# Leaving out the filler matmuls behind the sums of squares of the RMS norms in a two-layer diffusion trunk

**Trace summary.** The page is one execution under the profiler, slowest core; times in us unless marked ns, Lnnn a source line. Parts: engine busy times, 40 slices in busy tenths (PEclk is TensorE's granted clock), DMA queues, the critical chain, the costliest instruction groups (busy, mean ns, idle before and its releaser), DMA issues.

```text
span 1870.5 us, 23637 instructions; the slowest of 8 cores (1851.1 to 1870.5 us)
## 1 busy us (share of the span) xinstructions
PE 1539.3 (82%) x7972; PEld 722.9 (39%) x7972; DVE 499.5 (27%) x854; ACT 691.6 (37%) x1235; POOL 190.1 (10%) x210
## 2 busy tenths in 40 slices
PE   0795875899999786998899999788786899787756
PEld 0343651334444333443344444233221344255544
DVE  0312334342110421224312201543213310352201
ACT  1423347531111353775511113543445511355201
POOL 1000000001111010000011011000000122300111
PEclk9997886899999988558899999899887899899889
DMA  9765460225657586461356577644000499952899
GB/s 186 91 98 123 73 91 0 31 38 69 88 54 76 84 82 113 68 91 23 46 68 79 65 73 100 211 85 68 1 1 0 51 139 126 112 80 30 99 132 112
DMA packets 273203, 147.70 MB, mean 79 GB/s; under 512 B 115776, under 2 KB 262720, under 8 KB 273088
## 3 DMA queue, kind: packets, MB, share of 16 engines
q0 software_dynamic: 256992, 122.11, 54.6%
q1 hardware_dynamic: 16096, 24.07, 4.1%
HBM read 256.73 MB, written 11.53 MB: 143 GB/s over the span
## 4 chain that ended last, share of the span: by engine, by line
PE 67%; DMA 13%; ACT 8%; issue 6%; DVE 5%; SPq 0%; ACTq 0%; DVEq 0%; POOL 0%; POOLq 0%
PE ps L708 43%; PE ps L738 3%; PE ps L833 3%; DMA s_wb<-w_down 3%; PE ps L732 3%; PE ps L913 3%; DMA s_wb<-w_gu 3%; DVE s_td L1150 2%; DMA s_wb<-modw 2%; PE ps L844 2%; PE ps L916 2%; ACT s_sqr L948 2%; PE ps L885 2%; PE ps L856 1%; DMA k0T<-s_stg 1%
## 5 line engine op out<-in xcount | busy, mean ns | idle before, releaser
L708 PE MATMUL ps<-s_hT,s_wb 128*128 128x512 bf16 (+2 forms) x3264 | 663.9, 365 | 37.2 <-DMA s_wb<-w_gu 24.9
L708 PEld LDWEIGHTS ps<-s_hT,s_wb 128*128 128x128 bf16 x3264 | 319.1, 100 | 377.5 <-issue 51.5
L708 PE MATMUL ps<-s_big,s_wb 128*128 128x512 bf16 (+1 forms) x1056 | 218.7, 371 | 20.8 <-DMA s_wb<-w_down 20.6
L973 ACT ACTIVATE s_ta<-ps 128x512 f32<-128x512 f32 (+1 forms) x132 | 74.1, 562 | 364.6 <-PE ps L708 364.5
L732 PE MATMUL ps<-s_sqr,s_ones 128*128 128x512 bf16 (+2 forms) x240 | 99.8, 454 | 113.5 <-ACT s_sqr L948 105.1
L1163 DVE TENSOR_TENSOR s_big<-s_ta,ps 128x512 bf16<-128x512 f32 (+1 forms) x132 | 85.0, 644 | 371.0 <-PE ps L708 357.3
L738 PE MATMUL ps<-s_mask1t,s_ones 128*128 128x512 bf16 x660 | 168.7, 418 | 0.0
L1150 DVE SCALAR_TENSOR_TENSOR s_td<-s_M,s_mpar,s_rstd 128x512 f32<-128x512 f32 (+1 forms) x96 | 67.4, 702 | 377.3 <-ACT s_rstd L956 377.3
L1014 ACT ACTIVATE s_p<-ps 128x512 bf16<-128x512 f32 x224 | 126.3, 596 | 84.1 <-PE ps L856 68.7
L708 PEld LDWEIGHTS ps<-s_big,s_wb 128*128 128x128 bf16 x1056 | 105.7, 101 | 133.3 <-issue 26.8
L1331 POOL DMA_DIRECT2D s_wb<-w_gu x88 | 76.9, 878 | 780.7 <-PE ps L708 757.9
(11 more groups left out here) (118 smaller groups left out, 1150.3 us busy)
## 6 DMA issues: line engine op xcount, KB each, us to landing
s_wb<-w_gu POOLq DMA_DIRECT2D x88, 512.0 KB, 8.7
s_wb<-modw POOLq DMA_DIRECT2D x24, 1024.0 KB, 9.6
s_wb<-w_down POOLq DMA_DIRECT2D x32, 704.0 KB, 8.9
s_wb<-w_out POOLq DMA_DIRECT2D x8, 1024.0 KB, 9.3
s_wb<-w_in POOLq DMA_DIRECT2D x6, 1024.0 KB, 9.9
s_xT<-xp SPq DMA_DIRECT2D x2, 2048.0 KB, 32.7
s_wb<-w_in POOLq DMA_DIRECT2D x8, 512.0 KB, 12.7
s_wb<-w_qkv POOLq DMA_DIRECT2D x4, 1024.0 KB, 15.9
```

Of the source, the lines that this page charges most:

```text
L708: ins = e.matmul(out, a, b, start=i == 0, stop=i == len(pairs) - 1)
L973: e.activation(out=ta_t[:, s.ta % N_TA, 0:s.W], in_=banks[s.bg[0]][:, 0:s.W], func=AF.Silu).then_inc(*act_done.up())
```

**Timings so far.**

| what | value |
|---|---|
| median of 3 runs | 1869.69 us (1867.58 to 2046.34) |
| profiled execution | 1872.19 us, span of the slowest core (core 7) 1870.5 us |
| spans of the 8 cores | 1851.1 to 1870.5 us, mean granted TensorE clock 0.886 to 0.894 |
| TensorE busy | 1539.3 us (82%) |
| VectorE, ScalarE, GpSimd busy | 499.5, 691.6, 190.1 us |
| chain that ended last | TensorE 67%, DMA 13%, ScalarE 8%, issue 6%, VectorE 5%; line 738 (the fillers) 3%, line 732 (the sums) 3% |
| VectorE, norm behind a projection, line 1150 | 702 ns for one chunk |

**Reference program.**

```python
def rms_norm(x, g):
    xf = x.astype(jnp.float32)
    y = xf * lax.rsqrt(jnp.mean(xf * xf, axis=-1, keepdims=True) + EPS)
    return (y * g.astype(jnp.float32)).astype(x.dtype)

def trunk_layer(x, cond, layer, common, mix, ctx_kv):
    mod_w, mod_b, norm_g, w_gu, w_down = common
    m = jax.nn.silu(cond) @ mod_w + mod_b
    sh1, sc1, g1, sh2, sc2, g2 = jnp.split(m[:, None, :], N_MOD, axis=-1)
    h = rms_norm(x, norm_g[0]) * (1 + sc1) + sh1
    if layer % 2 == 0:
        mixed, kv = mixer_conv_diff(h, mix, layer, ctx_kv)   # conv heads and differential attention
    else:
        mixed, kv = mixer_window_gqa(h, mix, ctx_kv)         # windowed grouped-query attention
    x = x + g1 * rms_norm(mixed, norm_g[1])
    h = rms_norm(x, norm_g[2]) * (1 + sc2) + sh2
    gate, up = jnp.split(h @ w_gu, 2, axis=-1)
    f = (jax.nn.silu(gate) * up) @ w_down
    x = x + g2 * rms_norm(f, norm_g[3])
    return x, kv
# layers 0 and 1 over the context tokens (y_prompt, new k and v), then layers 0 and 1 over the latent tokens
```

**Modification.** The step "warm" is no longer put into the list, neither in the norm ahead of a projection (20 matmuls) nor in the one behind it (30), and its branch in TensorE's program goes. Since "warm" drew a PSUM bank from the rotation, later steps get other banks. Everything else stays.

```diff
-    def warm(self, n):
-        self.add("warm", n=n, bk=self.bank(evac=False))
-
     def prenorm(self, l, ci, nA, nB, t, s0, W, d0, ev, hver, hfree):
         g = s0 // 512
         bk = self.sumsq([(t, c, s0, ev(g, c)) for c in range(8)], W)
-        self.warm(20)
         rn = self.n("rn")
         self.add("rstd", bk=bk, W=W, scale=1.0 / 1024.0, rn=rn)
...
     def postnorm(self, l, ci, nG, g, W, x0, mver, xver):
         bk = self.sumsq([("M", c, g * 512, ("M", mver, g, c)) for c in range(8)], W)
-        self.warm(30)
         rn = self.n("rn")
         self.add("rstd", bk=bk, W=W, scale=1.0 / 1024.0, rn=rn)
...
-            elif k == "warm":
-                bank_free(s.bk)
-                for i in range(s.n):
-                    ins = e.matmul(banks[s.bk[0]][:, :], ones_t[:, :], mask1_t[:, 0:512], start=True, stop=True)
-                ins.then_inc(*pe_done.up())
```

**Forecast.** Around the norms the kernel was taken as bound by the chain sum, reciprocal root, eight VectorE chunks, next matmul. 28 us won less some 14 us of cold starts left 14 us (0.7%): 1856 us, range 1838 to 1874.

**After the run.** The edit saved 1.0% of the run time.

| | before | after |
|---|---|---|
| undisturbed runs, us | 1867.58, 1869.69, 1872.19 | 1847.66, 1850.79, 1851.01 |
| median of four runs, us | 1906.52 (1867.58 to 2046.34) | 1871.95 (1850.79 to 1911.92) |
| mean span of the 8 cores in the profiled execution, us | 1860.4 | 1840.4 |
| spans of the 8 cores, us | 1851.1 to 1870.5 | 1829.5 to 1849.1 |
| TensorE busy, us | 1539.3 (82%) | 1415.4 (77%) |

The ratio is 0.9899, 95% interval [0.9871, 0.9928]: 1.0% faster, which is 19 us of 1869 (13 to 24 us). Both medians of four hold runs in which cores of the chip had been clocked down, so the ratio is taken from undisturbed runs alone.

What follows compares the result with a forecast made beforehand.

Steps and rivals of the forecast that it cites:

- 28 us won at such places: Total predicted to come off where fillers stood ahead of ready work, before subtracting cold starts.
- 14 us for cold starts: About six starts the fillers had warmed, plus four places partly paid already, turn cold: some 14 us lost in all.
- Most fillers cover a wait that stays: At the norms, most of 168.7 us filler time covers waiting: eight chunks take 5.5 us, about as long as 20 fillers.
- 20 fillers hold up the projection of group 1: Behind group 0's projection, fillers delay work needing nothing of the norm: 5.4 us, as much again in the context pass's second layer.
- There are few such places: Only a few norms were said to have ready work behind the filler, where the chain of waits runs through it.
- 9 us from two times 30 fillers at the end of the first FFN: Fillers of 6.47 us each delay matmuls freeing a weight slot for modulation; second group's squares take some 3 us of it.
- 6.4 us at the latent tokens' gated projection: Ahead of that projection, 6.43 us of filler was said to stand in front of ready work.
- 2 us in the last layer: Some 2 us may come off in the last layer; no closer place given.
- The price of up to 2.6 us: Per cold start: after 3.75 us idle, 31 matmuls took 6.14 us where they take 3.57.
- The rival: Clock stays low through all 27 norms and first groups: 70 us lost against 28 won, 1911 us; over 2% slower: chance 0.05.

**Why the prediction had the right mechanism and missed two places.**

The main cause of the outcome: at a few norms the next matmuls were ready when the sum of squares ended, and the filler stood in front of them. Leaving out only the 160 fillers at seven such norms gave a ratio of 0.986 [0.981, 0.991], as much as leaving out all 660 (0.990 [0.987, 0.993]); leaving out the other 500 gave 1.003 [1.000, 1.007]. The forecast was 28 us won at such places less 14 us for cold starts, a gain of 14 us; measured were 19 us (13 to 24).

- *Most fillers cover a wait that stays: right.* With the other 500 gone and the 160 left at the places with ready work, the kernel did not become faster.
- *20 fillers hold up the projection of group 1 in each of the two context layers, 5.4 us each: right, less a cold start.* Net 4.2 us in each. On core 7 the projection's 64 matmuls took 15.67 us instead of 13.98, so 1.69 us of the 5.46 us of filler came back.
- *"There are few such places": this is the step that failed.* The prediction's list leaves out, without a reason, the norms of group 1 ahead of the FFN in both context layers, where the FFN's first 16 matmuls need only group 0. They gave 3.2 and 3.1 us. The chain that ended last ran through those fillers too (6.06 and 6.45 us on core 7), so the trace of the kernel before showed them. The gain is half of the filler's time because the matmuls behind the 16 wait for the norm's chunks.
- *9 us from two times 30 fillers at the end of the first FFN: 6.1.* The two fillers less 3 us are 9.9, not 9. Core 7, whose trace was read, gained 8.1 us there, four of the other cores 4.5 to 5.0. What ends next is VectorE's 16 adds, at 1.46 us for the two operations of a chunk: after the change the next norm's first chunk starts 0.84 us behind the last add on every core, so no more could come off.
- *6.4 us at the latent tokens' gated projection: 4.3 net,* as on core 7 1.87 us of cold start came back. *2 us in the last layer: none.* The two norms ahead of its FFN become 0.2 us shorter, and the FFN's first gate activations behind them then come 1.1 us later.
- *14 us for cold starts: too much.* The price of up to 2.6 us came from one convolution behind an idle stretch, and the prediction does not work out the 14. In the mean of the 8 cores the fillers ahead of the two projections of group 1 and of the gated projection took 5.8, 6.4 and 6.5 us, and 4.2, 4.2 and 4.3 us were won, so 6.0 us came back as cold starts. The stretches without ready work lost 5.1 us on balance. Together 11.1 us stand against the 14, and not all of them are shown to be the clock. The interval of the run with the other 500 out, from 1 us faster to 13 us slower, does not settle the size by itself. Three cold starts are clear, each on all 8 cores, and each at 0.0 in the run that kept those fillers: the first norm of the last layer (2.0 us), the latent tokens' first FFN (1.4 us at its first gate activations) and the first projection of the context pass's second layer (0.8 us).
- *The rival, that all 27 norms pay a cold start on the path and the kernel ends at 1911 us: did not happen.* The clock did fall, from 0.89 to 0.85 over the span, but mostly in the waits: behind one projection the norm's stretch was granted 0.61 instead of 0.87.

Taken together, in us, against the forecast: the group-1 norms add 6.3 to the gain, the first FFN's end takes 3 and the last layer 2 from it, the fillers ahead of the two projections were 1.4 longer than forecast, and the cold starts were over-priced by some 3. These errors partly cancel, so that the forecast of 14 us lies near the measured 19 is in part luck.

Not settled: some 2 us lost in the context pass between the first layer's end and the second layer's output projection, and some 2 us in the latent tokens' first FFN. Both also show with only the 160 fillers out, where the fillers of the norms around them were kept, so the clock is not shown to be the whole cause. In that FFN the 1.4 us of the cold start do not simply add up, since the cores differ by -4.5 to 9.0 us from before over the whole stretch, in which the chain before ran through weight loads.

The Trainium skill (TensorE: Matmul & The Clock Gate, Part 1, "What's actually happening") says that for modelling the penalty of the ramp at a kernel's start is under 1% of a typical span. No run here times that start by itself; the run with 500 fillers out, where many norms start cold, lost 0.34%, at most 0.71%, which agrees. The same section of the Trainium skill names two states of the gate, 1.2 and 2.4 GHz; an estimate from the upper one is 213 ns for 512 columns. The trace agrees: a 64-matmul projection with a granted clock of 1.00 took 13.98 us, 218 ns for each 512 columns.

**What to carry to other kernels.**

Ask at each filler what the engine would do next if the filler were not there: if the next instruction's inputs are ready, the filler costs its full length and gives back one cold start, here 5.5 us against 1.7; if they come later, it costs nothing and gives little, here 0.8 to 2.0 us at three norms. Read that from the order of the steps as well as from the chain of waits, and count work that is only partly ready: 16 ready matmuls were worth 3 us. Then look for what ends next, because a place gives only as much as the runner-up allows, and read it on more than one core: at the end of one FFN the same change gave 8.1 us on one core and 4.5 on another.

**What the runs showed of the hardware that was not expected.**

The mean granted clock of a core did not go with the kernel's time: it went from 0.89 to 0.85 with a gain of 1.0%, from 0.89 to 0.85 with no gain (500 fillers out), and stayed at 0.88 to 0.89 with a gain of 1.4% (160 out). The single sum of a 512-column tile takes 0.38 us by the trace where the fillers had run shortly before and 0.58 to 0.59 us where they had not. The sums of that norm come 1.46 us apart, and its last one took 0.59 us in both kernels, so the norm did not become longer by it.
